# A decoder layer in fp32 on eight cores: a new order of the mixing part, and constants made on GpSimd in place of being loaded

### Which function is being tuned?

```python
h = rmsnorm(x, g_pre_mix); proj = h @ w_in            # u 512 | q 8x64 | k 2x64 | v 2x64 columns
pool_out = einsum(trailing_mean(u, windows 2/4/8/16) - u, w_pool) * pool_scale
logits = q k^T / 8 + bias(distance), masked to 128 keys back; sink per head
p = exp(logits - m) / (sum + exp(sink - m)); attn_out = p v
x = x + rmsnorm(concat(pool_out, attn_out) @ w_out, g_post_mix)
h = rmsnorm(x, g_pre_ffn)
x = x + rmsnorm((silu(h @ w_gate) * (h @ w_up)) @ w_down, g_post_ffn)   # d_model 1024, d_ff 2816
```

### Which lines change?

- The broadcast rows are not loaded any more: the gains of both post norms, the scale of the pooling part and the band table come as single rows, and GpSimd copies them into all partitions (`partition_broadcast`). It makes the identity and the band matrix with `affine_select`.
- The halo of the pooling input is 32 tokens in place of 128: `pool_input_tail` takes the fp32 sum of both parts and the raw weights in four column tiles of TensorE, in place of the three products with 128 tokens.
- The halves of x are squared apart; the order of casts, exponentials, transposes and output products in the mixing part is new, with ten filling matmuls among the first transposes.
- In the feed-forward part the pieces that are cast ahead of each group's SiLU are given by a new table.

```diff
-G_PRE_MIX, G_PRE_FFN, SINKS, EPS_COL, IDENT = 0, KD, 2 * KD, 2 * KD + HEADS, 2 * KD + HEADS + 1
-N_SMALL = IDENT + P
...
+G_PRE_MIX, G_PRE_FFN, SINKS, EPS_COL = 0, KD, 2 * KD, 2 * KD + HEADS
+BAND_HALO = EPS_COL + 1
+N_SMALL = BAND_HALO + POOL_GROUPS * REACH
+SCALE_ROW, SHARES, G_MIX_ROW = 0, 1, 2
+N_ROWS = 4
...
+TAIL = 32
...
+FILL_HEAD = 10
...
-AHEAD = [4] * 9 + [0, 0]
+AHEAD = [8, 14, 20, 26, 32, 38, 44, 50, 56, 60, 62]
...
+        g_mix = x_raw[:, :, HALO, :]
+        g_last = bias[:, 4:8, :].rearrange("p h k -> p (h k)")
...
+        x_tail = sb("x_tail", [P, KD, TAIL])
...
+        u_tok = [pooled[:, :, :].rearrange("p g t -> p (g t)"), k_dup[:, :, :, :, :].rearrange("p a b c d -> p (a b c d)")]
...
+        ident = sb("ident", [P, P])[:, :]
+        band_own = sb("band_own", [P, POOL_GROUPS, TOK])
...
+        row_in = [pooled[32 * i:32 * i + 1, :, :].rearrange("p g t -> p (g t)") for i in range(N_ROWS)]
+        last_row = [scale_b[32 * h:32 * h + 1, :] for h in range(2)]
...
+                    what, i, _ = PIECES[n - RAW]
+                    if what == "u":
+                        sp.wait_ge(u_tail_used, i + 1)
...
             load_piece(PIECE[("out", 0)])
-            sp.dma_start(cst[:, :], consts).then_inc(const_in, 16)
             sp.dma_start(wp[:, :, :], w_pool).then_inc(wp_in, 16)
-            sp.dma_start(scale_b[:, :], scale_rows).then_inc(scale_in, 16)
...
             nc.gpsimd.memset(vv[:, :, :, :].bitcast(F32), 0.0).then_inc(zeros_ready, 1)
+            pool.wait_ge(zeros_ready, 1)
+            nc.gpsimd.affine_select(ident, vv[:, HI, 0, 0:P].bitcast(F32), [[1, P]], ALU.not_equal, 1.0, base=0,
+                                    channel_multiplier=-1).then_inc(ident_ready, 1)
+            pool.wait_ge(ident_ready, 1)
+            pool.wait_ge(rows_in, 16 * N_ROWS)
+            nc.gpsimd.partition_broadcast(band_own[:, :, :].rearrange("p g t -> p (g t)"),
+                                          row_in[SHARES]).then_inc(band_step, 1)
+            pool.wait_ge(band_step, 1)
+            nc.gpsimd.affine_select(band_own[:, :, :], band_own[:, :, :], [[0, POOL_GROUPS], [1, TOK]], ALU.is_ge, 0.0, base=0,
+                                    channel_multiplier=-1).then_inc(band_step, 1)
+            pool.wait_ge(band_step, 2)
+            for g, w in enumerate(WINDOWS):
+                nc.gpsimd.affine_select(band_own[:, g, :], band_own[:, g, :], [[-1, TOK]], ALU.is_ge, 0.0, base=w - 1,
+                                        channel_multiplier=1).then_inc(band_step, 1)
+            pool.wait_ge(band_step, 2 + POOL_GROUPS)
+            nc.gpsimd.tensor_tensor(band_own[:, :, :], band_own[:, :, :], ident.unsqueeze(1).broadcast_to([P, POOL_GROUPS, TOK]),
+                                    ALU.subtract).then_inc(band_ready, 1)
+            pool.wait_ge(band_ready, 1)
+            nc.gpsimd.partition_broadcast(scale_b[:, :], row_in[SCALE_ROW]).then_inc(scale_ready, 1)
+            pool.wait_ge(xt_full, 4)
+            pool.wait_ge(halo_squared, 2)
+            pool.wait_ge(scale_ready, 1)
+            for h in range(2):
+                if h == 1:
+                    pool.wait_ge(g_mix_ready, 1)
+                nc.gpsimd.partition_broadcast(g_mix[:, h, :], row_in[G_MIX_ROW + h]).then_inc(g_mix_ready, 1)
+            pool.wait_ge(g_mix_ready, 2)
             pool.wait_ge(wp_in, 16)
-            pool.wait_ge(scale_in, 16)
             nc.gpsimd.tensor_tensor(wp[:, :, :], wp[:, :, :], scale_b[:, :].rearrange("p (g d) -> p g d", g=POOL_GROUPS),
                                     ALU.mult).then_inc(wp_scaled, 1)
+            pool.wait_ge(g_last_in, 2 * 16)
+            pool.wait_ge(wp_scaled, 1)
+            for h in range(2):
+                if h == 1:
+                    pool.wait_ge(g_last_ready, 1)
+                nc.gpsimd.partition_broadcast(g_last[:, HALF * h:HALF * h + HALF], last_row[h]).then_inc(g_last_ready, 1)
...
+            for i in range(N_ROWS):
+                act.dma_start(row_in[i], rows[i:i + 1, :]).then_inc(rows_in, 16)
...
+            own_squares(0)
             act.wait_ge(small_in, 16)
...
-            high(PIECE[("q", 0)])
-            high(PIECE[("q", 1)])
-            nc.scalar.activation(squares[OWN], x_raw[:, :, OWN, :], ACT.Square, scale=1.0 / ROOT_D,
-                                 accum_out=x_mean[:, OWN:OWN + 1]).then_inc(own_squared, 1)
-            act.wait_ge(own_squared, 1)
-            act.wait_ge(halo_squared, 1)
+            for k in range(4):
+                input_hi(k)
+            high_kv(0)
+            high_kv(1)
+            own_squares(1)
...
-                nc.scalar.activation(dst, per_head(BANK_KV[b], 1), ACT.Copy, scale=rs_of[b]).then_inc(v_hi, 1)
+            values_hi(0)
             high(PIECE[("q", 3)])
-            load_table(ACT.Exp)
...
             await_used(act, PIECE[("q", 3)])
             nc.scalar.activation(q_parts[:, :, HI, :], ps[:, BANK_Q, :].rearrange("p (h d) -> p h d", h=HEADS), ACT.Copy,
                                  scale=rs_q).then_inc(q_hi, 1)
-            high(PIECE[("u", 1)])
+            act.wait_ge(kt_full, 1)
+            nc.scalar.copy(kk[:, HI, :, :], ps[:, BANK_KT, :].rearrange("p (v k) -> p v k", v=KV_HEADS)).then_inc(kk_hi, 1)
             act.wait_ge(qt_full, 1)
             nc.scalar.copy(q_t[:, 0:4, :], ps[:, BANK_QT[0], :].rearrange("p (h t) -> p h t", h=4)).then_inc(qt_act, 1)
             high(PIECE[("u", 2)])
+            load_table(ACT.Exp)
             high(PIECE[("u", 3)])
...
+            exponential(0)
+            exponential(1)
             high(PIECE[("out", 0)])
...
+            await_used(act, PIECE[("u", 3)])
             nc.scalar.activation(u_tok[OWN], ps[:, BANK_U[OWN], :], ACT.Copy, scale=rs_of[OWN]).then_inc(u_own_ready, 1)
-            probs_hi(0)
+            exponential(4)
+            high(PIECE[("out", 1)])
             act.wait_ge(pooled_full, 1)
             nc.scalar.copy(pooled[:, :, :], ps[:, BANK_POOLED, :].rearrange("p (g t) -> p g t", g=POOL_GROUPS)).then_inc(pooled_ready, 1)
-            act.wait_ge(logits_ready, HEADS)
-            act.dma_start(g_mix, g_rows[0]).then_inc(g_mix_in, 16)
-            high(PIECE[("out", 1)])
-            probs_hi(1)
+            high(PIECE[("out", 2)])
             act.wait_ge(mixed_full, 1)
             nc.scalar.copy(mix_t[:, HI, 0:POOL_GROUPS, :],
                            ps[:, BANK_MIXED, :].rearrange("p (g t) -> p g t", g=POOL_GROUPS)).then_inc(mixed_hi, 1)
-            high(PIECE[("out", 2)])
+            exponential(5)
+            probs_hi(0, 0)
+            exponential(6)
...
+            high(PIECE[("out", 5)])
             attended_hi(0)
+            high(PIECE[("out", 6)])
             attended_hi(1)
-            high(PIECE[("out", 3)])
-            for i in range(4, 8):
-                high(PIECE[("out", i)])
-            high(FIRST_FFN)
+            high(PIECE[("out", 7)])
             load_table(ACT.Sqrt)
...
-            rest = list(range(FIRST_FFN + 8, len(PIECES)))
             for g in range(GROUPS):
+                if g:
+                    for n in range(AHEAD[g - 1] + 2, AHEAD[g]):
+                        high(FIRST_FFN + n)
                 silu_of(g)
-                for _ in range(2):
-                    high(rest.pop(0))
+                for n in range(AHEAD[g], AHEAD[g] + 2):
+                    high(FIRST_FFN + n)
+                if g == GROUPS - 6:
+                    for h in range(2):
+                        act.dma_start(last_row[h], last_rows[h:h + 1, :]).then_inc(g_last_in, 16)
                 hidden_hi(g)
-                for _ in range(AHEAD[g]):
-                    high(rest.pop(0))
-                if g == GROUPS - 4:
-                    act.dma_start(g_last, g_rows[1]).then_inc(g_last_in, 16)
+            for n in range(AHEAD[-1] + 2, len(PIECES) - FIRST_FFN):
+                high(FIRST_FFN + n)
             load_table(ACT.Sqrt)
+            act.wait_ge(g_last_ready, 2)
...
-                                    kk[:, HI, :, :].bitcast(F32), ALU.subtract).then_inc(kk_lo, 1)
+            at = [xg[:, p, :, TOK - TAIL:TOK].bitcast(F32) for p in (HI, LO)]
+            nc.vector.tensor_tensor(x_tail[:, :, :], at[HI], at[LO], ALU.add).then_inc(x_tail_ready, 1)
...
+            dve.wait_ge(rs_tail_full, 1)
+            nc.vector.tensor_copy(rs_tail, ps[:, BANK_U[HALO], 0:1]).then_inc(rs_tail_ready, 1)
...
             dve.wait_ge(bias_in, 16)
-            for slot in range(HEADS):
-                biased_logits(slot)
-                if slot >= 2 and slot % 2 == 0:
-                    negated_max(slot - 1)
-            negated_max(HEADS - 1)
+            biased_logits(0)
+            biased_logits(1)
+            low(PIECE[("u", 2)])
+            biased_logits(2)
+            negated_max(1)
+            biased_logits(3)
+            low(PIECE[("u", 3)])
+            biased_logits(4)
+            negated_max(3)
+            biased_logits(5)
+            dve.wait_ge(u_tail_used, 4)
```

(212 more changed lines are left out.)

195 lines of the change are left out of this document (65 added, 130 removed).

### Where does the old version spend its time?

One profiled execution on the slowest core, in us unless ns is written; L12 is line 12 of the kernel. 1 busy time (PEld: TensorE's weight loads), 2 busy tenths in 40 slices (PEclk: granted clock), 3 DMA queues, 4 the chain that ended last, 5 costly groups with the idle time before them and its releaser, 6 DMA issues.

```text
span 172.7 us, 2122 instructions; the slowest of 8 cores (168.8 to 172.7 us)
## 1 busy us (share of the span) xinstructions
PE 152.2 (88%) x732; PEld 125.8 (73%) x732; DVE 134.9 (78%) x193; ACT 119.9 (69%) x184; POOL 2.3 (1%) x6
## 2 busy tenths in 40 slices
PE   6569897999999989989999999999999999139970
PEld 6458775887988758868888888888888878037850
DVE  0065987599999989699998989898988886573624
ACT  3147984739789879998868695959587674482740
POOL 2000000110000000000000000000000000000000
PEclk9999999999999999999999999999999999957998
DMA  4899999999999999999999999999999999930003
GB/s 100 224 307 331 333 329 295 354 338 326 333 291 332 309 321 348 338 300 331 338 312 355 318 255 323 335 355 324 317 346 321 346 336 305 294 145 3 4 0 121
DMA packets 13691, 48.75 MB, mean 282 GB/s; under 512 B 1520, under 2 KB 1648, under 8 KB 13552
## 3 DMA queue, kind: packets, MB, share of 16 engines
q1 hardware_dynamic: 13248, 47.49, 85.2%
q10 hardware_dynamic: 432, 1.13, 2.2%
HBM read 48.08 MB, written 0.52 MB: 282 GB/s over the span
## 4 chain that ended last, share of the span: by engine, by line
PE 45%; DMA 28%; DVE 14%; ACT 8%; issue 3%; DVEq 0%; SPq 0%; ACTq 0%
PE ps L641 13%; PE ps L642 13%; PE ps L643 13%; DMA raw<-w_down 12%; DMA raw<-w_gate_up 11%; DVE split L435 8%; DMA raw<-w_kv 4%; ACT split L261 4%; DVE split L442 1%; PE ps L752 1%; PE ps L729 1%; PE ps L832 1%; DVE xg L450 1%; ACT scale_b L362 1%; DVE logits L573 1%
## 5 line engine op out<-in xcount | busy, mean ns | idle before, releaser
L435 DVE TENSOR_TENSOR split<-raw,split 128x1024 fp32r<-128x1024 f32 x82 | 97.9, 1234 | 11.6 <-ACT split L261 11.4
L261 ACT CAST split<-raw 128x1024 fp32r<-128x1024 f32 x82 | 82.5, 1049 | 9.4 <-DMA raw<-w_gate_up 6.3
L641 PE MATMUL ps<-split,attn 128*128 128x512 f32 x88 | 36.0, 409 | 0.0
L642 PE MATMUL ps<-split,attn 128*128 128x512 f32 x88 | 35.0, 398 | 0.0
L643 PE MATMUL ps<-split,attn 128*128 128x512 f32 x88 | 34.9, 397 | 0.0
L643 PEld LDWEIGHTS ps<-split,attn 128*128 128x128 f32 x88 | 16.9, 193 | 3.7
L641 PEld LDWEIGHTS ps<-split,attn 128*128 128x128 f32 x88 | 17.0, 193 | 3.4
L642 PEld LDWEIGHTS ps<-split,attn 128*128 128x128 f32 x88 | 17.0, 193 | 3.3
L641 PE MATMUL ps<-split,xg 128*128 128x512 f32 (+1 forms) x40 | 15.2, 379 | 3.7 <-DVE split L442 2.0
L643 PE MATMUL ps<-split,xg 128*128 128x512 f32 (+1 forms) x40 | 14.4, 361 | 0.0
L642 PE MATMUL ps<-split,xg 128*128 128x512 f32 (+1 forms) x40 | 14.4, 360 | 0.0
(11 more groups left out here) (114 smaller groups left out, 197.4 us busy)
## 6 DMA issues: line engine op xcount, KB each, us to landing
raw<-w_gate_up SPq DMA_DIRECT2D x44, 512.0 KB, 17.2
raw<-w_down SPq DMA_DIRECT2D x22, 512.0 KB, 16.7
raw<-w_out SPq DMA_DIRECT2D x8, 512.0 KB, 19.1
raw<-w_q SPq DMA_DIRECT2D x4, 512.0 KB, 12.3
raw<-w_u SPq DMA_DIRECT2D x4, 512.0 KB, 17.2
x_raw<-x_tok SPq DMA_DIRECT2D x2, 512.0 KB, 7.6
raw<-w_kv SPq DMA_DIRECT2D x2, 512.0 KB, 8.9
bias<-bias_rows SPq DMA_DIRECT2D x1, 1024.0 KB, 18.0
```

Source lines behind the costliest of these rows:

```text
L261: nc.scalar.copy(part(n, HI), raw[:, n % RAW, 0:PIECES[n][2]]).then_inc(hi_by_act, 1)
L435: nc.vector.tensor_tensor(part(n, LO), raw[:, n % RAW, 0:PIECES[n][2]], part(n, HI).bitcast(F32), ALU.subtract).then_inc(lo_by_dve, 1)
L641: nc.tensor.matmul(to, x[HI], w[HI], start=start, stop=False)
L642: nc.tensor.matmul(to, x[HI], w[LO], start=False, stop=False)
```

### How long did it take before?

| | |
|---|---|
| time, median of 3 (lowest, highest) | 172.81 us (172.39, 178.65) |
| profiled execution | 174.44 us |
| its span, slowest core (the others) | 172.7 us (168.8 to 170.7) |
| busy on that core | PE 152.2, VectorE 134.9, ScalarE 119.9, GpSimd 2.3 us |
| moved by DMA | 48.75 MB, 282 GB/s over the span |
| mean granted clock, that core | 0.976 |

### What was expected?

The DMA engines, streaming 42 MB of weights per core, were taken as the bound; 172.8 less 5.0 (bytes) less about 2.5 (end) gave 165.3, put at 165.5 us, 161.5 to 170 with 8 chances in 10.

### What happened to the run time?

The edit cost 12.3% of the run time.

The changed kernel takes 194.1 us (median of 4, 193.81 to 194.37) where the kernel before takes 173.11: 1.123 times as long (95% interval 1.118 to 1.127). 165.5 us had been forecast.

A forecast was written before the change was run, and what follows sets the result against it.

The forecast's parts named there:

- The step that failed: GpSimd's added bands and row copies: results wanted only from about 40 us on, so counted as 0 us.
- The counter-case: Mixing part: GpSimd's band late or VectorE slowed, TensorE waits 5 us or more; 177 us; slower by over 2%: 0.05.
- The bytes no longer loaded: Gains, band table and scale rows, 1.61 MB at 320 GB/s: 5.0 us less, last weights 4.5 to 5 us earlier.
- The smaller halo: Pool projection on TensorE: 5.3 us of matmuls go, some 2 us come; feed-forward part starts about 3 us earlier.
- The sum: Whole kernel: 172.8 less 5.0 for bytes less about 2.5 for the end gives 165.3, put at 165.5 us.
- the new order at the end: Two casts fewer before group 9's SiLU free it some 3 us sooner; about 2.5 us, half of stop and slow stretch.

### Why was the prediction wrong?

**The main cause.** The changed kernel takes 194.1 us in place of 173.1 because GpSimd stands still at a load ahead of its first select and at each change from select to row copy, to tensor_tensor, to row copy, to tensor_tensor: six loads in the trace, five of them on the path, each a stop of 6.8 to 14.9 us over the cores. With the two tensor_tensors moved to VectorE, and nothing else but one explicit load at the start, the kernel (called one-load below) took 165.89 us where the kernel before took 169.21 beside it. With four loads put back into the one-load kernel by hand and no work added, the spans of its cores at a granted clock over 0.9 went from 162 to 187 us (medians; the time of the slowest core went from 165.9 to 203.3 us, but there part of the cores ran at about 0.8 with the added loads only).

Where the time went, in microseconds from the first instruction, by the starts in the traces (slowest core of each; the one-load kernel on another chip):

| | before | changed | one-load |
|---|---|---|---|
| first transposes of x | 6.75 | 15.36 | 7.07 |
| pooling product of the own block | 42.71 | 60.03 | 37.72 |
| product with the pooling weights | 45.39 | 67.06 | 40.32 |
| first input tile of the feed-forward part | 62.91 | 89.27 | 60.48 |
| end | 172.7 | 192.6 | 163.8 |

Between the last two columns, the head costs 8.3 us (identity late); up to the pooling product 14.0 more (VectorE waits for the gain rows, because it wants to write where the single rows lie); up to the product with the weights 4.4 more (TensorE waits 3.46 us for the scaled weights, made behind another load, where it waits 0.68 us for ScalarE in the one-load kernel, and the pooling product itself ran at a clock of 0.50). The stretch behind it is 2.1 us longer, since TensorE, at a granted clock of 0.50 from 50 to 73 us, ran the small products there and the first five matmuls of the output projection slower, the latter 0.42 to 0.59 us from start to start in place of 0.23 to 0.34. That is 28.8 us, and the feed-forward part adds nothing: 103.3 us in both.

**The step that failed: "The results are wanted from about 40 us on, so I count nothing for them".** GpSimd's new work was priced at nothing, as if an idle engine with 40 us of time could not be late. The busy time would have allowed it: 13.9 us in all. What was left out is what stands between instructions, the loads, and the one result that is wanted at about 7 us and not at 40, the identity. The trace of before could show neither: its identity was loaded, and its one load (MODIFY_POOL_CONFIG under L252, at 1.4 us) stood ahead of a tensor_tensor that waited 32 us for a transfer, which would hide a stop:

```profile
33.83 1.35 POOL L252 TENSOR_TENSOR wp<-wp,scale_b 128x512 f32<-128x512 f32 x1 [32.35 <-DMA scale_b<-scale_rows]
```

**The counter-case,** that GpSimd's band is late or slows VectorE, so that TensorE waits 5 us or more in the mixing part and the kernel takes 177 us, **named the right place** and had 5% for every loss over 2%. It named no loads, and its size was off: TensorE stood for 10.4 us at the head (1.9 before), 17.2 and 3.5 us later. Its other half, a slower VectorE beside GpSimd, did not happen: the low-part casts took 1,226 ns apiece in the changed kernel and 1,234 before, and the two in the middle of GpSimd's selects 1.26 and 1.21 us.

**The bytes no longer loaded, "5.0 us".** They did go, 48.75 to 47.13 MB, and in the one-load kernel the transfers run dry some 6 us sooner than before, by my estimate from the DMA share: 1.02 and 0.26 before, from 140 to 150 and from 150 to 160 us, 0.61 and 0.01 there. But no term of 5 us can be found in the time, as the end does not follow the transfers. From the first feed-forward tile to the end, the changed kernel took 103.3 us, the one-load kernel 103.3, the one with four added loads 103.3 (a core at a clock of 0.941) and the changed one with the identity loaded 103.1 (one at 0.956), though their transfers stood differently at its start (DMA share 0.54 from 90 to 100 us in the changed kernel, 0.94 from 60 to 70 in the one-load kernel). The one-load kernel in the last stretches (windows: length, busy time of TensorE, its weight loads, VectorE, ScalarE and GpSimd with counts, granted clock, DMA share, GB/s):

```profile
120.00:140.00 20.00, 20.00 (x91) 16.45 (x91) 18.95 (x21) 14.72 (x18) 0.00 (x0) 1.00 1.00 334
140.00:150.00 10.00, 10.00 (x48) 8.16 (x47) 7.10 (x9) 5.76 (x9) 0.00 (x0) 1.00 0.61 211
150.00:160.00 10.00, 8.20 (x35) 5.81 (x33) 6.87 (x10) 7.33 (x13) 0.00 (x0) 1.00 0.01 2
```

48 matmuls in ten microseconds with the last weights already landing: TensorE bounds this part now, not the transfers. The kernel before took 109.8 us for the same part on its slowest core and 105.4 to 108.9 on the seven others, so TensorE's stop and the low clock near its end (7.28 and 6.22 us busy of ten, from 140 and from 150 us, the latter at a clock of 0.66) were worth 2.1 to 6.5 us on that chip. Whether the bytes or the new order of the casts freed them was not tried apart.

**The smaller halo, which "lets the feed-forward part start about 3 us earlier".** In the kernel without stops it starts 2.4 us earlier on the slowest cores (60.48 against 62.91). The size held; the halo was not tried apart from the new order of the mixing part, so that it is the cause is not shown.

**The sum.** The forecast of 165.5 us fits the one-load kernel's 165.89, but in part by chance: the kernel before took 169.2 us on that chip, so the gain without stops is 3.3 us, ratio 0.979 (0.973 to 0.985), and not the 7.5 that was summed (5.0 for the bytes, about 2.5 for the new order at the end). On another chip, by the cores at a clock over 0.93, it was 4.5 us (162.4 against 166.9). Bytes and the end's order were counted as two terms where TensorE, busy without a stop from 80 to 150 us in the one-load kernel, left room for little more than one; this is a reading of the trace, and no run took the terms apart.

### What carries over to other kernels?

Price an engine's new work by what stands between its instructions too: on GpSimd, look in the trace for MODIFY_POOL_CONFIG rows between instructions of different kinds (here 6.8 to 14.9 us at each of five), and keep to kinds that had no such row between them (here select with row copy, in the one-load kernel, or select with tensor_tensor, in the kernel before with the identity made on GpSimd), moving the odd one to another engine. A buffer lent to rows that another engine still has to copy makes whoever writes it next wait for that engine (here VectorE, 18.5 us). And when two terms both relieve the same stretch, bound their sum by the busy time of the engine that is next in line.

### What did the runs show of the hardware that was not expected?

- A load at the head can cost nothing that the trace shows: the same select behind the same memset and a load began at 1.68 and 1.71 us in two kernels that have no other load, and at 14.3 to 16.3 us in two that have five and three more. That what is loaded survives from one execution to the next is concluded from these kernels, not seen directly.
- The stop at a load varied. On one core of the changed kernel it was 13.52 us between 31 and 45 us, at a DMA share of 0.99, and 7.05 us between 59 and 66 us, at 0.27, both ahead of a tensor_tensor. Over the eight cores the first of these took 10.3 to 14.9 us and the second 6.8 to 7.2. That the traffic is the reason was not tried.
- The timeline has no row for a load; under the line of the next instruction, or of the `load_library` in the source, stand two rows of the sequencer, 1 to 127 ns apiece in the changed kernel, that do not show its length. It shows as idle time "<-issue" ahead of the instruction behind it, and in the chain of waits as "issue", 25% of the changed kernel's span.
